# Strassen's seven products in alternate pairs of output tiles of three feed-forward up projections

## The diff under test

In the three parts, the pairs of tile indices 1, 3, 5, 7 and 9 of 11 are computed by Strassen's scheme on 2x2 blocks: the two halves of the output tiles' features (the pair's two tiles), the even and odd blocks of 128 input features, and the two halves of the positions. Seven products of 256 positions replace eight, for gates and for values, each accumulated in PSUM and partly read out in between. VectorE builds sums of the pair's raw weight slabs (four additions of 128x1024 per pair) and, once per part, four sums of the inputs; seven formed slabs per pair are split where four were. The first down projection runs over 12 tiles and the second over 10. The normalised inputs ahead of the shift go to 16 buffers of their own so that the input sums can read them. The number of slabs read from memory stays.

```diff
+PARTS = ((0, 12), (12, 10))
+FAST = (1, 3, 5, 7, 9)
+FORMS = ("11", "12", "s2", "s1", "s3", "s4", "22")
...
+    def source(self, kind, r):
+
+        return self.Z if kind == "s1" else self.st[(r + {"12": 1, "s4": 1, "s3": 2, "22": 3}.get(kind, 0)) % NST]
...
+    def fast_pair(self, key, p, up):
+        m, w = self.m, self.w
+        g, n0, r0 = 2 * p, self.cur.at // 8, len(self.specs) // 8
+        for row, k in ((0, 0), (0, 1), (1, 0), (1, 1)):
+            self.specs += [(*up, c128((2 * i + k) * 128), c128(at + (g + row) * 128)) for at in (0, DFF) for i in range(4)]
+        self.plan += [(kind, r0) for kind in FORMS]
+        self.freed += [("sum", n0 + 5), ("lo", n0 + 5), ("lo", n0 + 4), ("lo", n0 + 6)]
+        self.cur.at += 56
+        ring = tuple(range(8))
+        def plain_form(k, h):
+            return [[t[2 * i + k][:, part(h)] for i in range(4)] for t in (m.HH, m.HL)]
+        def turned_form(t):
+            w.wait_ge("form lo", key, t)
+            return [[a[t][:, 256 * i:256 * i + 256] for i in range(4)] for a in (m.TH, m.TL)]
+        for step, kind in enumerate(FORMS):
+            n = n0 + step
+            w.wait_ge("lo", n)
+            s = n % NWS
+            hi, lo = plain_form(*{"11": (0, 0), "12": (1, 0), "s4": (1, 1)}[kind]) if kind in ("11", "12", "s4") else turned_form(("s1", "s2", "s3", "22").index(kind))
+            for x, name in enumerate(("gate", "val")):
+                bank = ("A", "B", "A", "E", "A", "E", "A")[step]
+                out = (key, name, bank, g)
+                if step in (0, 1, 3):
+                    b = self.bank(out, ring)
+                else:
+                    b = m.ps[self.banks[out]]
+                    w.wait_ge("kept", key, g, x, (None, None, 0, None, 1, 2, 3)[step])
+                for i in range(4):
+                    cols = slice(512 * x + 128 * i, 512 * x + 128 * i + 128)
+                    wh, wl = m.wh[s][:, cols], m.wl[s][:, cols]
+                    self.mm(b[:, 0:256], wh, hi[i], i == 0 and step in (0, 1, 3), False)
+                    self.mm(b[:, 0:256], wh, lo[i], False, False)
+                    self.mm(b[:, 0:256], wl, hi[i], False, i == 3, *([("q", key, g, x, step)] if i == 3 else []), *([("used", n)] if x and i == 3 else []))
+    def fast_ffn(self, key, after, up, down):
+        m = self.m
+        dense = (0, 1, 2, 3, 4)
+        def one(name, g):
+            finish(self.linear((key, name, g), fe(c128((0 if name == "gate" else DFF) + g * 128), *up, 8), m.HH, m.HL, None, dense))
+        for half, (first, count) in enumerate(PARTS):
+            self.w.stamp("pe ffn", key, half)
+            for p in range(first // 2, (first + count) // 2):
+                if p == 0:
+                    self.three_linear([(key, "gate", 0), (key, "val", 0), (key, "gate", 1)], [fe(c128(at), *up, 8) for at in (0, DFF, 128)], m.HH, m.HL, key, dense)
+                    one("val", 1)
+                elif p in FAST:
+                    self.fast_pair(key, p, up)
+                else:
+                    for g in (2 * p, 2 * p + 1):
+                        one("gate", g)
+                        one("val", g)
+            if half:
+                self.w.stamp("inputs free", after)
+            for i in range(8):
+                specs = [(down[0], down[1], c128((first + j) * 128), c128(i * 128)) for j in range(count)]
+                ready = [("lo", key, "f", first + j) for j in range(count)]
+                if half and i == 7:
+                    self.last_linear((key, "down", half, i), specs, m.AH, m.AL, ready, dense, after)
+                else:
+                    finish(self.linear((key, "down", half, i), specs, m.AH, m.AL, ready, dense))
+            self.pad()
...
-        if n < self.slabs:
-            self.w.wait_ge("slab", n)
+        if n < len(self.plan):
+            kind, r = self.plan[n]
+            if kind[0] == "s":
+                self.w.wait_ge("sum", n)
+            else:
+                self.w.wait_ge("slab", r + {"12": 1, "22": 3}.get(kind, 0))
             if n >= NWS:
                 self.w.wait_ge("used", n - NWS)
-            wh, st = (split_columns(a, n in self.narrow) for a in (self.m.wh[n % NWS], self.m.st[n % NST]))
+            wh, st = (split_columns(a, kind == "plain" and r in self.narrow) for a in (self.m.wh[n % NWS], self.m.source(kind, r)))
             self.act(wh, st, ACT.Copy, ("hi", n))
...
+    def input_forms(self, key):
+        for t in range(4):
+            self.w.wait_ge("form", key, t)
+            self.act(self.m.TH[t], self.m.TF[t], ACT.Copy, ("form hi", key, t), scale=-1.0 if t == 1 else 1.0)
+            yield
+    def finish_pair(self):
+        if self.tail is not None:
+            self.tail()
+            self.tail = None
+    def fast_pair(self, key, p, j):
+        m, w, g = self.m, self.w, 2 * p
+        def keep(step, k, bank):
+            for x, name in enumerate(("gate", "val")):
+                w.wait_ge("q", key, g, x, step)
+                self.act(m.kept[x][k], self.ps(key, name, bank, g)[:, 0:256], ACT.Copy, ("kept", key, g, x, k))
+        for step in range(7):
+            finish(self.spend(8))
+            if step == 0:
+                self.finish_pair()
+            if step in (0, 2, 3, 4):
+                keep(step, {0: 0, 2: 1, 3: 2, 4: 3}[step], "E" if step == 3 else "A")
+        w.wait_ge("c1", key, g, 0)
+        self.act(m.c1[0], m.c1[0], ACT.Silu, (key, "silu", g))
+        w.wait_ge(key, "f", g)
+        self.half((key, "f", g), m.c1[0], m.AH[j])
+        def tail():
+            if g >= 2:
+                w.wait_ge("lo", key, "f", g - 1)
+            w.wait_ge("q", key, g, 0, 6)
+            self.act(m.y2[:, part(0)], self.ps(key, "gate", "A", g)[:, 0:256], ACT.Silu, ("free", (key, "gate", "A", g)), scale=-1.0)
+            w.wait_ge("c22", key, g, 0)
+            self.act(m.y2[:, part(1)], m.c22[0], ACT.Silu, (key, "silu", g + 1), scale=-1.0)
+            w.wait_ge(key, "f", g + 1)
+            self.half((key, "f", g + 1), m.y2, m.AH[j + 1])
+        self.tail = tail
...
-        if n < self.slabs:
-            self.w.wait_ge("hi", n)
-            wl, st, wh = (split_columns(a, n in self.narrow) for a in (self.m.wl[n % NWS], self.m.st[n % NST], self.m.wh[n % NWS].bitcast(F32)))
+        if n < len(self.plan):
+            m, w = self.m, self.w
+            kind, r = self.plan[n]
+            w.wait_ge("hi", n)
+            wl, st, wh = (split_columns(a, kind == "plain" and r in self.narrow) for a in (m.wl[n % NWS], m.source(kind, r), m.wh[n % NWS].bitcast(F32)))
             self.tt(wl, st, wh, SUB, ("lo", n))
+            s = [m.st[(r + k) % NST] for k in range(4)]
+            if kind == "11":
+                w.wait_ge("slab", r + 2)
+                w.wait_ge("slab", r + 3)
+                self.tt(m.Z, s[2], s[3], ADD, ("sum", n + 3))
+            if kind == "12":
+                w.own()
+                self.tt(s[2], s[2], s[0], ADD, ("sum", n + 3))
+                self.tt(s[0], s[0], m.Z, ADD, ("sum", n + 1))
+            if kind == "s2":
+                w.own()
+                self.tt(s[1], s[1], s[0], ADD, ("sum", n + 3))
...
+    def input_forms(self, key, l, sub):
+        m, w = self.m, self.w
+        at = 24 * sub
+        (e0, e1), (o0, o1), T = m.even, m.odd, m.TF
+        def shift(i):
+            return m.mod[l][:, at + 2 * i + 1:at + 2 * i + 2]
+        def low(t):
+            w.wait_ge("form hi", key, t)
+            if t == 1:
+                self.stt(m.TL[t], T[t], -1.0, m.TH[t].bitcast(F32), MUL, SUB, ("form lo", key, t))
+            else:
+                self.tt(m.TL[t], T[t], m.TH[t].bitcast(F32), SUB, ("form lo", key, t))
+        pairs = m.mod[l][:, at:at + 8].rearrange("p (i k) -> p i k", k=2)
+        w.own()
+        self.tt(m.dsh, pairs[:, :, 1], pairs[:, :, 0], SUB)
+        self.tt(T[0], e0, e1, SUB, ("form", key, 0))
+        w.own()
+        cols = [slice(256 * i, 256 * i + 256) for i in range(4)]
+        for i, c in enumerate(cols):
+            self.stt(T[1][:, c], T[0][:, c], shift(i), o1[:, c], ADD, ADD, *([("form", key, 1)] if i == 3 else []))
+        yield
+        for i, c in enumerate(cols):
+            self.stt(T[2][:, c], o1[:, c], m.dsh[:, i:i + 1], e1[:, c], ADD, SUB, *([("form", key, 2)] if i == 3 else []))
+        w.own()
+        for i, c in enumerate(cols):
+            self.stt(T[3][:, c], T[1][:, c], shift(i), o0[:, c], SUB, SUB, *([("form", key, 3)] if i == 3 else []))
+        yield
+        for t in (1, 0, 2, 3):
+            if t == 1:
+                w.own()
+            low(t)
+            yield
+    def finish_pair(self):
+        if self.tail is not None:
+            self.tail()
+            self.tail = None
+    def fast_pair(self, key, p, j):
+        m, w, g = self.m, self.w, 2 * p
+        def summed(out, kept, x, name, bank, step, *points):
+            w.wait_ge("kept", key, g, x, kept)
+            w.wait_ge("q", key, g, x, step)
```

(141 more changed lines are left out.)

## The program it belongs to

```python
def _swiglu(x, w_in, w_out):
    a, b = jnp.split(x @ w_in, 2, axis=-1)
    return (jax.nn.silu(a) * b) @ w_out
...
        n = _modulate(_rmsnorm_2(h, norm_g[l, 2]), mod[:, 2, 0], mod[:, 2, 1])
        h = h + 0.5 * mod[:, 2, 2] * _swiglu(n, ffn_w_in[l, 1], ffn_w_out[l, 1])
```

## Where the time went without the edit

| | before |
|---|---|
| time, median of 3 | 3326.79 us |
| the profiled execution, its span | 3326.3 us |
| TensorE matmuls busy | 3285.8 us (99%), 20115 of them |
| VectorE busy | 1819.3 us (55%) |
| ScalarE busy | 1290.9 us (39%) |
| chain of waits that ended last | TensorE 93%, VectorE 4%, ScalarE 2% |
| granted TensorE clock | full in all 40 slices |
| split of a slab | 1218 ns on VectorE, 1048 ns on ScalarE |

### One profiled run, no edit

The page is one execution under the profiler, slowest core; times in us unless marked ns, Lnnn a source line. Parts: engine busy times, 40 slices in busy tenths (PEclk is TensorE's granted clock), DMA queues, the critical chain, the costliest instruction groups (busy, mean ns, idle before and its releaser), DMA issues.

```text
span 3326.3 us, 47255 instructions
## 1 busy us (share of the span) xinstructions
PE 3285.8 (99%) x20115; PEld 2688.0 (81%) x20115; DVE 1819.3 (55%) x3063; ACT 1290.9 (39%) x2160; POOL 118.7 (4%) x211
## 2 busy tenths in 40 slices
PE   8999999999999999999999999999999999999998
PEld 6878767888888888887778888888888877788887
DVE  6575764678666655665655533353334565553333
ACT  5233565335344422334543322242223455342222
POOL 1000000101000011100000000000000000000000
PEclk9999999999999999999999999999999999999999
DMA  4011103655544365643112222322323321223222
GB/s 157 22 58 31 39 27 107 222 177 196 183 146 137 131 226 202 241 140 100 47 55 95 96 95 95 101 90 96 101 96 109 105 76 45 83 89 101 95 97 69
DMA packets 101730, 364.10 MB, mean 109 GB/s; under 512 B 11776, under 2 KB 13888, under 8 KB 100880
## 3 DMA queue, kind: packets, MB, share of 16 engines
q1 hardware_dynamic: 77040, 272.14, 24.5%
q0 software_dynamic: 24480, 88.95, 8.1%
HBM read 358.94 MB, written 2.10 MB: 109 GB/s over the span
## 4 chain that ended last, share of the span: by engine, by line
PE 93%; DVE 4%; ACT 2%; issue 0%; DMA 0%; POOL 0%; DVEq 0%; ACTq 0%; POOLq 0%
PE ps_run L459 91%; PE ps_run L849 1%; DVE wl L2054 1%; ACT nrm L1267 1%; DVE nrm L2061 0%; ACT wh L1267 0%; PE ps_run L1118 0%; ACT HH L1267 0%; DVE HL L2061 0%; DVE msk L2058 0%; ACT bias L1267 0%; DVE X L2061 0%; DMA vec<-vec 0%; DVE L L2270 0%; DVE HL L2054 0%
## 5 line engine op out<-in xcount | busy, mean ns | idle before, releaser
L459 PE MATMUL ps_run<-HH,wh 128*128 128x512 f32 (+1 forms) x2776 | 1063.3, 383 | 10.0 <-DVE nrm L2061 3.0
L459 PE MATMUL ps_run<-HH,wl 128*128 128x512 f32 (+1 forms) x2776 | 1045.7, 377 | 0.0
L459 PE MATMUL ps_run<-HL,wh 128*128 128x512 f32 (+1 forms) x2776 | 1043.8, 376 | 0.5 <-DVE HL L2054 0.5
L2054 DVE TENSOR_TENSOR wl<-st,wh 128x1024 fp32r<-128x1024 f32 (+1 forms) x511 | 622.2, 1218 | 710.9 <-ACT wh L1267 710.9
L1267 ACT ACTIVATE wh<-st 128x1024 fp32r<-128x1024 f32 (+1 forms) x511 | 534.7, 1048 | 712.9 <-PE ps_run L459 711.2
L459 PEld LDWEIGHTS ps_run<-HH,wh 128*128 128x128 f32 x2776 | 522.5, 188 | 113.9 <-DVE HL L2061 4.5
L459 PEld LDWEIGHTS ps_run<-HL,wh 128*128 128x128 f32 x2776 | 522.7, 188 | 96.8 <-issue 3.8
L459 PEld LDWEIGHTS ps_run<-HH,wl 128*128 128x128 f32 x2776 | 522.3, 188 | 96.4
L459 PE MATMUL ps_run<-AH,wh 128*128 128x512 f32 (+1 forms) x1167 | 446.5, 383 | 0.0
L459 PE MATMUL ps_run<-AH,wl 128*128 128x512 f32 (+1 forms) x1167 | 440.8, 378 | 0.0
L459 PE MATMUL ps_run<-AL,wh 128*128 128x512 f32 (+1 forms) x1167 | 440.6, 378 | 0.0
(11 more groups left out here) (426 smaller groups left out, 3320.2 us busy)
## 6 DMA issues: line engine op xcount, KB each, us to landing
st<-wst SPq DMA_DIRECT2D x511, 512.0 KB, 3.3
mb<-ada POOLq DMA_DIRECT2D x144, 512.0 KB, 4.6
cw<-cw POOLq DMA_DIRECT2D x4, 1024.0 KB, 6.3
X<-xT SPq DMA_DIRECT2D x8, 256.0 KB, 5.8
X<-xT POOLq DMA_DIRECT2D x8, 256.0 KB, 4.1
out<-X SPq DMA_DIRECT2D x16, 128.0 KB, 1.8
kc<-kc POOLq DMA_DIRECT2D x1, 1073.5 KB, 7.0
mb<-cond POOLq DMA_DIRECT2D x2, 512.0 KB, 6.7
```

The source lines that it names most:

```text
L459: i = self.e.matmul(out, lhsT, rhs, start=start, stop=stop, skip_group_check=True)
L2054: self.e.tensor_tensor(out, a, b, op).then_inc(*self.w.done(*points))
```

## Forecast, written ahead of the run

The prediction took TensorE to bound the three parts: 3326.8 us, less 23.4 us saved by Strassen pairs, plus 24 us of waits in the parts' first Strassen pairs, gave about 3328 us, range 3316 to 3338 us.

## On the chip

New time over old: 1.0091, so slower.

The changed kernel took 3356.61 us (median of 4 runs, 3356.16 to 3357.48) against 3326.2 us for the kernel before on the same chip (median of 4 runs): a ratio of 1.0091, 95% interval 1.0077 to 1.0106. It is 30 us slower. The profiled execution's span is 3354.4 us.

What follows compares the result with a forecast made beforehand.

Steps and rivals of the forecast that it cites:

- A Strassen pair saves 1.5 to 1.6 us, 23.4 us over 15 pairs.: TensorE's matmuls in the three parts: a plain pair takes 21.7 us, a Strassen pair 20.2 us; 23.4 us saved.
- Behind a plain pair there are 2 us of slack at every step, so no wait there.: Strassen pairs behind a plain pair: with slabs two ahead, VectorE has about 2 us of slack, so TensorE never waits.
- The forecast's rival of 1 us of wait in each later Strassen pair: Later Strassen pairs also wait about 1 us each, giving 3340 us; slower by over 0.2% had chance 0.27.
- its work in a Strassen pair was put at 17 us: VectorE in a Strassen pair of 20.2 us: seven splits, four sums and small work make some 17 us.
- The first Strassen pair of a part waits 5.1 us, then 2.8 us, because VectorE builds the input sums.: First Strassen pair of each part: TensorE waits about 5.1 us, then 2.8 us; 8 us per part, 24 us in three.
- Waits cost their own length.: Unstated in the forecast: TensorE's waits in the three parts entered the sum at their bare length, 24 us.

## Review

### Why the prediction was wrong

The forecast was 3328 us, no change; the kernel took 3356.6 us. The main cause is the hand-over of PSUM banks. With the choice of banks alone changed to the one whose use ended first, the kernel took 3328.0 us, 28.6 us less, and the same as before the change.

- *A Strassen pair saves 1.5 to 1.6 us, 23.4 us over 15 pairs.* Right. Half-width matmuls start 0.120 us apart in the pairs, full-width ones 0.226 us. With a PSUM bank chosen by whose use ended first, the second pair of each part plain and the input sums spread over four tiles, the kernel took 3310.7 us: 12 Strassen pairs gave 16.0 us, with 2.8 us of waits left.
- *Behind a plain pair there are 2 us of slack at every step, so no wait there.* This is the step that failed. It counted when a slab's halves are ready and left out when a bank is free; the plain tiles behind a Strassen pair had no term in the sum at all. The Strassen pairs walk over all eight banks and the plain tiles over five, each with its own counter, so an output could fall on a bank that was still being read. It did so at the first pair of the first part, with a wait of 11.1 us, and at seven other places, with waits of 0.7 to 3.9 us, 15.4 us in sum. Five of the seven, 13.7 us, stand right behind a Strassen pair, four of them at a plain tile and one at a down projection. The forecast's rival of 1 us of wait in each later Strassen pair named neither the place nor the cause. VectorE also had more room than thought: its work in a Strassen pair was put at 17 us and is about 13.4 us (12.64 of 19.00 us in the trace).
- *The first Strassen pair of a part waits 5.1 us, then 2.8 us, because VectorE builds the input sums.* Right as a mechanism and near in size. Leaving those sums out of the middle part alone took away its waits and 9.8 us. With the banks mended, each first wait is 5.1 us, and the second, put at 2.8 us, is 1.0, 0.4 and 1.2 us in the three parts: 18.0 us in all, where 24 us were counted. In the first part as changed, though, the bank of the second value tile stood in front. It came free only when VectorE had done the input halves, a slab's split and two slab sums, so one wait of 11.1 us took the place of those of 5.1 and 1.0 us.
- *Waits cost their own length.* This was never said and went into the sum. Behind seven waits of 2.3 to 11.1 us the granted clock was 0.50, the 1.2 GHz level, and some 31 us of work ran at about half pace, 14.7 us lost. With idle time in front of these seven places filled by matmuls whose output is used nowhere, the kernel took 3348.4 us, 8.2 us less, though the releasing work came no earlier. The Trainium skill, page "TensorE: Matmul & The Clock Gate", Part 1, tells of the same two levels, set by how busy the engine has lately been, and the trace agrees. The page warns that clock events in a trace may mislead; here the distances between matmuls, 0.214 us against 0.120 us, bear them out.

That the kernel with the banks mended came out at the forecast 3328 us is partly luck. The forecast was one of this change with banks always free, and two of its errors cancel there: 6 us of waits counted too much (24 us against 18.0 us), and 5.8 us of slow clock left out.

### What to carry to other kernels

When new tiles join a ring of PSUM banks, write down for each claim which tile held the bank and what frees it; two counters over the same banks met eight times here, and taking the bank whose use ended first cost nothing. The Trainium skill, page "Perfetto Trace Analysis", section "Optimizing Tensor Performance", asks that independent groups of matmuls rotate through different banks; here both groups rotated, and they still met. Set one-time work of an engine that others wait on (here some 11 us of input sums) where its queue has room, over several tiles, and not in front of its next slab. Where TensorE was never idle, count a new wait of some microseconds at more than its length; here seven waits of 33 us in sum cost a further 14.7 us.

### What the runs showed of the hardware

A wait of 2 us can cost more than it looks. Behind a wait of 2.27 us the granted clock was 0.50, from the first matmul on, in the kernel after. The line of the windows view gives the stretch and its length, busy us and count of TensorE's matmuls, its weight loads, VectorE, ScalarE and GpSimd, then the granted clock, the DMA share and GB/s:

```profile
2143.56:2146.90 3.34, 3.34 (x8) 2.66 (x9) 2.29 (x4) 0.88 (x2) 0.00 (x0) 0.50 0.32 114
```

That wait so cost about 2.3 us of idle time and 1.7 us of slower work. The price is not the same each time: behind one wait of 3.93 us 3.1 us of work ran at the lower level, behind another of the same length 5.7 us. Behind waits of 1.33 us and of 0.94 us the granted clock was 1.00 and nothing was lost beyond the wait.
